# Routing ahead of the expert passes: row and gate arithmetic on GpSimd, row scaling inside the first pass, filler matmuls ahead of the gather

**Trace summary.** The page is one execution under the profiler, slowest core; times in us unless marked ns, Lnnn a source line. Parts: engine busy times, 40 slices in busy tenths (PEclk is TensorE's granted clock), DMA queues, the critical chain, the costliest instruction groups (busy, mean ns, idle before and its releaser), DMA issues.

```text
span 1560.7 us, 21656 instructions
## 1 busy us (share of the span) xinstructions
PE 1514.2 (97%) x7897; PEld 1320.2 (85%) x7897; DVE 1228.0 (79%) x1055; ACT 997.2 (64%) x1018; POOL 158.6 (10%) x209
## 2 busy tenths in 40 slices
PE   7999999999998979999999999999999999999996
PEld 7989999999998968888888888888888888888884
DVE  4787755544498678888888888888888888888888
ACT  5855333333485367777777777777778777777773
POOL 1036200001113229100000000000000000000002
PEclk9999999999999989999999999999999999999998
DMA  6243999344133449999999999999999999999994
GB/s 194 88 135 109 281 305 275 95 146 138 55 115 108 153 152 399 385 368 384 367 366 391 361 369 373 372 368 373 380 363 383 369 369 374 381 356 372 379 364 150
DMA packets 243921, 447.40 MB, mean 287 GB/s; under 512 B 8966, under 2 KB 94022, under 8 KB 243872
## 3 DMA queue, kind: packets, MB, share of 16 engines
q1 hardware_dynamic: 239296, 436.17, 78.2%
q0 software_dynamic: 2960, 9.73, 2.0%
q10 hardware_dynamic: 1615, 0.85, 0.2%
HBM read 421.60 MB, written 25.12 MB: 286 GB/s over the span
## 4 chain that ended last, share of the span: by engine, by line
PE 66%; DVE 2%; ACT 1%; issue 0%; DVEq 0%; ACTq 0%
PE ps L1591 21%; PE ps L1593 21%; PE ps L1592 21%; PE ps L1931 2%; PE ps L1921 0%; DVE scratch L1180 0%; DVE y L1182 0%; PE ps L1815 0%; ACT hn L997 0%; DVE yt L1573 0%; PE ps L1788 0%; DVE w_lo L512 0%; PE ps L1674 0%; DVE yt L1543 0%; ACT x_hi L933 0%
## 5 line engine op out<-in xcount | busy, mean ns | idle before, releaser
L524 DVE TENSOR_TENSOR w_lo<-raw,w_hi 128x2048 fp32r<-128x2048 f32 x336 | 769.8, 2293 | 126.5 <-ACT w_hi L519 124.8
L519 ACT ACTIVATE w_hi<-raw 128x2048 fp32r<-128x2048 f32 x336 | 643.5, 1915 | 132.1 <-PE ps L1593 132.1
L1591 PE MATMUL ps<-w_hi,xg_hi 128*128 128x512 f32 x896 | 355.3, 397 | 3.1 <-DVE xg_lo L1501 3.1
L1592 PE MATMUL ps<-w_lo,xg_hi 128*128 128x512 f32 x896 | 354.2, 395 | 0.0
L1593 PE MATMUL ps<-w_hi,xg_lo 128*128 128x512 f32 x896 | 354.1, 395 | 0.0
L1591 PEld LDWEIGHTS ps<-w_hi,xg_hi 128*128 128x128 f32 x896 | 168.9, 189 | 43.0 <-DVE xg_lo L1501 3.3
L1593 PEld LDWEIGHTS ps<-w_hi,xg_lo 128*128 128x128 f32 x896 | 168.9, 189 | 40.3
L1592 PEld LDWEIGHTS ps<-w_lo,xg_hi 128*128 128x128 f32 x896 | 169.1, 189 | 39.6
L1591 PE MATMUL ps<-x_hi,w_hi 128*128 128x336 f32 x580 | 188.8, 326 | 10.1 <-DVE x_lo L1126 3.9
L1593 PE MATMUL ps<-x_hi,w_lo 128*128 128x336 f32 x580 | 186.2, 321 | 0.0
L1592 PE MATMUL ps<-x_lo,w_hi 128*128 128x336 f32 x580 | 186.1, 321 | 0.0
(11 more groups left out here) (276 smaller groups left out, 1863.7 us busy)
## 6 DMA issues: line engine op xcount, KB each, us to landing
raw<-in_moe_w_gate_dram SPq DMA_DIRECT2D x112, 1024.0 KB, 7.5
raw<-in_moe_w_up_dram SPq DMA_DIRECT2D x112, 1024.0 KB, 7.8
raw<-in_moe_w_down_dram SPq DMA_DIRECT2D x112, 1024.0 KB, 7.4
raw<-in_w_in_dram SPq DMA_DIRECT2D x11, 1024.0 KB, 5.1
raw<-in_ffn_w_gate_dram SPq DMA_DIRECT2D x11, 1024.0 KB, 6.0
raw<-in_ffn_w_up_dram SPq DMA_DIRECT2D x11, 1024.0 KB, 6.4
raw<-in_w_out_dram SPq DMA_DIRECT2D x8, 1024.0 KB, 5.1
obuf<-ones SPq DMA_DIRECT2D x15, 512.0 KB, 7.9
```

The lines of the kernel that those rows point to most:

```text
L519: nc.scalar.activation(hi, r, ACT.Copy).then_inc(hi_done, 1)
L524: nc.vector.tensor_tensor(lo, r, hi.bitcast(F32), ALU.subtract).then_inc(lo_done, 1)
L1591: nc.tensor.matmul(out, a_hi, b_hi, start=start, stop=False)
L1592: nc.tensor.matmul(out, a_hi, b_lo, start=False, stop=False)
```

**Old kernel.**

- median of 3 runs: 1562.29 us (1561.85 to 1566.26)
- the profiled execution's own time: 1562.58 us
- its span, first to last instruction: 1560.7 us
- mean granted TensorE clock: 0.988
- busy: TensorE, VectorE, ScalarE, GpSimd: 1514.2, 1228.0, 997.2, 158.6 us
- the routing, end of the rank matmuls to the start of pass 0: 555.0 to 570.6 us
- the expert passes: from 570.6 us to about 1541 us

**Task.**

```python
def _moe(x, router_w, wg, wu, wd):
    b, t, d = x.shape
    xf = x.reshape(b * t, d)
    logits = (xf @ router_w).astype(jnp.float32)
    top_val, top_idx = lax.top_k(logits, TOP_K)
    gates = jax.nn.softmax(top_val, axis=-1)
    combine = jnp.sum(jax.nn.one_hot(top_idx, N_EXPERTS, dtype=jnp.float32) * gates[..., None], axis=1)
    y = jnp.zeros((b * t, d), jnp.float32)
    for e in range(N_EXPERTS):
        y = y + combine[:, e:e + 1] * _swiglu(xf, wg[e], wu[e], wd[e]).astype(jnp.float32)
    return y.astype(x.dtype).reshape(b, t, d)
```

**Change tried.**

1. VectorE makes `sel` before the gate difference and copies the rank sums from PSUM to `ranks_sb`. Rows, `cnt`, `jump` and `row_i` are computed by GpSimd from that copy, in 27 linked instructions (reductions become folds of three adds and a copy); so are the output rows and the gates' arrangement, behind the scatters. VectorE keeps three gate operations.
2. ScalarE loads Exp's table with a dummy ahead of its wait for the gate difference. The three scalings `hs` move into pass 0, one each behind slots 5, 8 and 11; pass 0 is written out ahead of ScalarE's loop. GpSimd's scatters wait for all three as before.
3. `gathered_hi` and `gathered_lo` are split by half: the first half behind slot 0, the second behind slot 1.
4. TensorE runs twelve fp32 128x128 matmuls into bank 6 ahead of its wait for `hn` and `sel`.
5. SyncE waits for `x_rows` and loads `xs` behind the load of slot 16 and the store of `o`, in place of behind slot 10.

```diff
+    WARM_ROUTE = 12
+    ROWS_AT = (5, 8, 11)
...
                         sp.dma_start(dst, src).then_inc(landed[n % RAW], 16)
-                        if i == gate_slot(2):
+                        if i == gate_slot(3):
+
+                            sp.wait_ge(o_done, p * 2 + 2)
+                            sp.dma_start(obuf_chunks[ds(p, 1)].rearrange("a p d -> p (a d)"), o[:]
+                                         ).then_inc(o_stored, 16)
 
                             sp.wait_ge(x_rows, 1)
                             sp.wait_ge(gather_done, p * 2 + 2)
                             sp.dma_start(xs[:], xg_chunks[ds(p + 1, 1)].rearrange("a p d -> p (a d)")
                                          ).then_inc(x_in, 16)
-                        if i == gate_slot(3):
-
-                            sp.wait_ge(o_done, p * 2 + 2)
-                            sp.dma_start(obuf_chunks[ds(p, 1)].rearrange("a p d -> p (a d)"), o[:]
-                                         ).then_inc(o_stored, 16)
...
+            def fold_experts(x, out):
+
+                for n in (4, 2, 1):
+                    link(nc.gpsimd.tensor_tensor(x[:, :, 0:n], x[:, :, 0:n], x[:, :, n:2 * n], ALU.add))
+                link(nc.gpsimd.tensor_copy(out, x[:, :, 0]))
+
+            def pick_expert(out, values):
+                link(nc.gpsimd.tensor_tensor(prod[:].rearrange("p (t k) e -> p t k e", t=3), hot2[:], values, ALU.mult))
+                fold_experts(prod, out[:].rearrange("p t k -> p (t k)"))
+
+            pool.wait_ge(ranks_copied, 1)
+            pick_expert(rank, ranks_sb[0:TT, 0:3].unsqueeze(2).broadcast_to([TT, 3, 2, NE]))
+            link(nc.gpsimd.tensor_copy(cnt[:], ranks_sb[:, 3, :]))
...
+            pick_expert(jump, key_e[0:TT].unsqueeze(1).unsqueeze(1).broadcast_to([TT, 3, 2, NE]))
...
+            link(nc.gpsimd.tensor_tensor(row[:], row[:], jump[:], ALU.add))
+            nc.gpsimd.tensor_copy(row_i[:], row[:]).then_inc(rows_done, 1)
+
             pool.wait_ge(filled, 16 * (2 * CHUNKS + 1))
             pool.wait_ge(hn_scaled, 3)
             pool.wait_ge(rows_done, 1)
...
+            nc.scalar.activation(table_load[:, 1:2], ones[0:1, 0:1], ACT.Exp)
             act.wait_ge(gap_done, 1)
-            for t in range(3):
-                act.wait_ge(hn_done, 3 + t + 1)
-                nc.scalar.activation(hs[:, t, :], hn[:, t, :], ACT.Copy, scale=nt[0:TT, t, 1:2]).then_inc(hn_scaled, 1)
             nc.scalar.activation(gt[:, :, 1], gt[:, :, 0], ACT.Exp).then_inc(exp_done, 1)
...
                 for i in range(ES):
                     split_hi_pass(act, p, i)
-                    if i == 0:
-                        gathered_hi(p)
+                    if i < 2:
+                        gathered_hi(p, i)
                     else:
                         after(i - 2)
-
-            with act.Fori(0, NE) as p:
+                    if i in rows_at:
+
+                        t = rows_at.index(i)
+                        act.wait_ge(hn_done, 3 + t + 1)
+                        nc.scalar.activation(hs[:, t, :], hn[:, t, :], ACT.Copy, scale=nt[0:TT, t, 1:2]
+                                             ).then_inc(hn_scaled, 1)
+
+            expert_pass(0, ROWS_AT)
+            with act.Fori(1, NE) as p:
                 expert_pass(p)
...
-            link(nc.vector.tensor_tensor(gt[:, :, 0], top[:, :, 1], top[:, :, 0], ALU.subtract))
-            nc.vector.tensor_tensor(gt[:, :, 0], gt[:, :, 0], nt[0:TT, :, 1], ALU.mult).then_inc(gap_done, 1)
...
+            link(nc.vector.tensor_tensor(gt[:, :, 0], top[:, :, 1], top[:, :, 0], ALU.subtract))
+            nc.vector.tensor_tensor(gt[:, :, 0], gt[:, :, 0], nt[0:TT, :, 1], ALU.mult).then_inc(gap_done, 1)
+            nc.vector.tensor_copy(ranks_sb[:].rearrange("p t e -> p (t e)"), ps[:, 7, 0:4 * NE]).then_inc(ranks_copied, 1)
...
-            def gathered_lo(p):
-                for i, x in enumerate((X0, X1)):
-                    dve.wait_ge(xg_hi_done, p * 2 + (i + 1))
...
+            def gathered_lo(p, i):
+                dve.wait_ge(xg_hi_done, p * 2 + (i + 1))
...
-            def keep_busy(n):
+            def keep_busy(n, bank=7):
                 for _ in range(n):
-                    nc.tensor.matmul(ps[:, 7, 0:P], ident[:], ones[:], start=True, stop=True)
+                    nc.tensor.matmul(ps[:, bank, 0:P], ident[:], ones[:], start=True, stop=True)
...
+            keep_busy(WARM_ROUTE, 6)
             pe.wait_ge(hn_done, 6)
             pe.wait_ge(sel_ready, 3)
```

More of the change, by code:

```diff
@@ L230, in hybrid_trunk @@
         hot = sb("hot", [TT, 4, NE], F32, moe)
-        prod = sb("prod", [TT, 3, 2, NE], F32, moe)
+        prod = sb("prod", [TT, 6, NE], F32, moe)
+        ranks_sb = sb("ranks_sb", [P, 4, NE], F32, moe)
         rank = sb("rank", [TT, 3, 2], F32, moe)
@@ L732, in fold @@
                 link(nc.gpsimd.tensor_tensor(out, x[:, :, 0], x[:, :, 1], ALU.add))
+            def fold_experts(x, out):
[8 more added lines that the diff above has]
+            link(nc.gpsimd.tensor_copy(cnt[:], ranks_sb[:, 3, :]))
+            for c, out in enumerate((extra, key_e)):
+                link(nc.gpsimd.tensor_scalar(out[:], cnt[:], float(P * (c + 1)), None, ALU.is_gt))
+            link(nc.gpsimd.tensor_tensor(extra[:], extra[:], key_e[:], ALU.add))
+            link(nc.gpsimd.tensor_tensor(before_e[:], extra[:].unsqueeze(1).broadcast_to([P, NE, NE]), earlier_e[:],
+                                         ALU.mult))
+            fold_experts(before_e, key_e[:])
+            link(nc.gpsimd.tensor_scalar(key_e[:], key_e[:], float(P), None, ALU.mult))
+            link(nc.gpsimd.tensor_tensor(key_e[:], key_e[:], extra_base[:], ALU.add))
+            pick_expert(jump, key_e[0:TT].unsqueeze(1).unsqueeze(1).broadcast_to([TT, 3, 2, NE]))
+            link(nc.gpsimd.tensor_scalar(row[:], rank[:], P - 0.5, None, ALU.is_gt))
+            link(nc.gpsimd.tensor_tensor(jump[:], jump[:], row[:], ALU.mult))
+            link(nc.gpsimd.tensor_tensor(jump[:], jump[:], rank[:], ALU.add))
+            link(nc.gpsimd.tensor_scalar(row[:], top_f[:], float(P), None, ALU.mult))
+            link(nc.gpsimd.tensor_tensor(row[:], row[:], jump[:], ALU.add))
+            nc.gpsimd.tensor_copy(row_i[:], row[:]).then_inc(rows_done, 1)
             pool.wait_ge(filled, 16 * (2 * CHUNKS + 1))
@@ L774, in gather_outputs @@
                     in_offset=bass.IndirectOffsetOnAxis(ap=out_row_i[:, i, t:t + 1], axis=0)).then_inc(done, 16)
-            pool.wait_ge(out_rows_done, 1)
+            pool.wait_ge(gates_done, 1)
+            first_row, gap, step_up = row[:, :, 0], last_pos[:], early_gate[:]
+            link(nc.gpsimd.tensor_tensor(gap, first_row, row[:, :, 1], ALU.subtract))
+            for i, under in enumerate((ALU.is_lt, ALU.is_ge)):
+                link(nc.gpsimd.tensor_scalar(lower[:, i, :], gap, 0.0, None, under))
+            link(nc.gpsimd.tensor_tensor(step_up, gap, lower[:, 0, :], ALU.mult))
+            link(nc.gpsimd.tensor_tensor(out_row[:, 0, :], row[:, :, 1], step_up, ALU.add))
+            link(nc.gpsimd.tensor_tensor(out_row[:, 1, :], first_row, step_up, ALU.subtract))
+            for i in (0, 1):
+                link(nc.gpsimd.tensor_tensor(out_gate[:, i, :], lower[:, i, :], gt[:, :, 2], ALU.mult))
+                link(nc.gpsimd.tensor_tensor(part_gate[:, i, :], lower[:, 1 - i, :], gt[:, :, 3], ALU.mult))
+            link(nc.gpsimd.tensor_tensor(out_gate[:], out_gate[:], part_gate[:], ALU.add))
+            link(nc.gpsimd.tensor_scalar(out_row[:], out_row[:], float(P), None, ALU.add))
+            link(nc.gpsimd.tensor_copy(out_row_i[:], out_row[:]))
+            pool.sem_inc(out_rows_done, 1)
             link(nc.gpsimd.tensor_scalar(last_base[:], eids_f[0:TT, 6:7], -float(P), -float(P * NE), ALU.mult, ALU.add))
@@ L1006, in _, with gathered_hi @@
             token_squares(og[:, 0], [(t, 1) for t in range(3)], lambda t, i: act.wait_ge(evac, GROUP[("htok", t, 1)] + 1), hn_sq)
+            nc.scalar.activation(table_load[:, 1:2], ones[0:1, 0:1], ACT.Exp)
             act.wait_ge(gap_done, 1)
[L1009 to L1011 removed]
             nc.scalar.activation(gt[:, :, 1], gt[:, :, 0], ACT.Exp).then_inc(exp_done, 1)
[L1014 to L1019 removed]
+            def gathered_hi(p, i):
+                act.wait_ge(gather_done, p * 2 + (i + 1))
+                nc.scalar.activation(xg_hi[:, 4 * i:4 * i + 4, :], (X0, X1)[i].rearrange("p (k s) -> p k s", k=4), ACT.Copy
+                                     ).then_inc(xg_hi_done, 1)
             def out_copy(p):
@@ L1042, in after @@
                         out_copy(p)
-                nc.scalar.activation(table_load[:], ones[0:1, 0:1], ACT.Silu)
+                nc.scalar.activation(table_load[:, 0:1], ones[0:1, 0:1], ACT.Silu)
                 for i in range(ES):
                     split_hi_pass(act, p, i)
-                    if i == 0:
-                        gathered_hi(p)
+                    if i < 2:
+                        gathered_hi(p, i)
```

(18 more changed lines are left out.)

12 lines of the change are left out of this document (4 added, 8 removed).

**Effect.** About level: a run takes 0.44% more time than it did.

Five runs of the changed kernel have a median of 1571.14 us (1569.62 to 1572.89), five of the kernel before 1564.21. The ratio is 1.0044, 95% interval 1.0030 to 1.0057: 6.9 us slower (4.7 to 8.9). The forecast was 6.8 us more: 5.0 gained, 11.8 lost.

A forecast was written before the change was run, and what follows sets the result against it. The expert passes were taken to go at TensorE's pace. From the median 1562.29 us, 5.0 gained against 10.2 (stall) and 1.6 (clock) lost, 6.8 more, gave 1569.1 us; range 1560.5 to 1574.5.

The forecast's parts named there:

- `sel` and the start of pass 0: Routing into pass 0: earlier `sel` and freer ScalarE and VectorE start slot 1 at 570.0, not 575.03; gain 5.0 us.
- Matmuls ahead of the gather: TensorE before the gather: twelve fp32 matmuls cost 0 to 0.5 us, taken as 0; no gain taken, at most 1.7.
- Row arithmetic on GpSimd: GpSimd after the rank copy: 27 linked instructions give the rows at 582, needed at 597, so hidden by 15 us.
- Scalings in the pass: ScalarE in pass 0: three scalings of 1.08 us delay it 0 to 0.3, taken as 0; the third ends at 596.9.
- The order on SyncE: SyncE behind load 16: late scatters put `x_rows` at 615.1 and hold slot 17's load; TensorE stalls 10.2 us.
- The clock behind it: TensorE at slot 17: the idle stretch lowers the clock, costing another 1.6 us (0 to 3.2).
- The bounds of the stall: Slot 17 of pass 0: ready at 618.3, 2.3 us late, at best; at 632, 16 late, at worst.
- The fit of the Trainium skill: Scatter landing: 2.0 us plus bytes over 436 GB/s estimates 3.1 us, making the sum 3.0 lower; measured rows were used instead.
- a covered wait: Rival at SyncE: `x_rows` within 9 us of the third scaling, the whole 5.0 gain remains, 1557.3 us; chance 0.09.
- Quick scatters: Rival at GpSimd's scatters: short issues and landings, a stall of 2 to 6 us eats the gain, 1562.5; chance 0.20.
- A full split before each issue: Rival at GpSimd: each of six scatter issues waits a full `w_lo`, the last starts 6.3 us later, 1575.4; chance 0.09.
- The unwon start: Rival at pass 0: slot 1 starts near 575 after all, only the loss remains, 1573 to 1574 us; chance 0.07.

The follow-up runs named there:

- e3: The changed kernel with the three scalings back ahead of pass 0, SyncE's wait still behind load 16: 0.5 us below the kernel before (ratio 0.9997).
- e6: As e1, but ScalarE and VectorE take both gather halves behind slot 0: 0.6 us below the kernel before (ratio 0.9996).
- e4: As e1, but without the matmuls ahead of the gather: 4.8 us below the kernel before (ratio 0.9969).
- e2: The changed kernel with the scalings behind slots 2, 5 and 8 in place of 5, 8 and 11: 2.2 us above the kernel before (ratio 1.0014).
- e1: The changed kernel with SyncE's wait for `x_rows` and load of `xs` behind load 28 in place of 16: 3.9 us below the kernel before (ratio 0.9975).
- e8: The changed kernel with SyncE's wait and load of `xs` behind load 22 in place of 16: 4.5 us below the kernel before (ratio 0.9971).
- b1: The kernel before, with only SyncE's wait for `x_rows` and load of `xs` moved from behind load 10 to behind load 28: +0.6 us (ratio 1.0004).
- e10: The changed kernel with each token tile's two scatters waiting for that tile's own scaling only: 0.9 us above the kernel before (ratio 1.0006).
- e5: As e1, but with 20 matmuls ahead of the gather in place of 12: 4.2 us below the kernel before (ratio 0.9973).
- e9: As e5, with ScalarE's `w_hi` of slot 0 moved ahead of its wait for the gate difference: 5.5 us below the kernel before (ratio 0.9965).

**Why the prediction was right.**

By its own steps, with 2.16 us added to its moments for the later start of this execution:

- *`sel` and the start of pass 0.* Gain 5.0 forecast, 5.1 measured. The gather started at 562.12 (559.96 + 2.16). ScalarE's first split started at 563.92 (561.9 + 2.16 = 564.06). e3 and e6 show what it consists of: ScalarE free of the scalings 4.2, the halves apart 2.15 (each measured with the other in place, so they overlap).
- *Matmuls ahead of the gather.* No gain taken, none that the runs can tell (e4). They did move the clock's fall from ahead of the gather into it.
- *Row arithmetic on GpSimd.* Forecast 582 (584.2), measured 585.15, with 14.88 us to spare. That the mean of 1.13 gave the right sum is in part luck: the instructions were either 0.2 to 0.3 or 2.1 to 2.3 us long, and the same 27 took 22.7 us here, 20.3 in e2 and 11.9 in e3, by how many met one of VectorE's splits. One that did, a split and below it GpSimd's instruction, which ends 0.06 behind it:

```profile
569.14 2.29 DVE L528 TENSOR_TENSOR w_lo<-raw,w_hi 128x2048 fp32r<-128x2048 f32 x1 [0.40 <-ACT w_hi L523]
```

```profile
569.17 2.32 POOL L757 TENSOR_TENSOR key_e<-key_e,extra_base 128x8 f32<-128x8 f32 x1
```

The Trainium skill, "SBUF — State Buffer", section "SBUF: two separate sides", has a VectorE operation with two SBUF inputs and a GpSimd operation that reads SBUF exclude one another for a whole instruction. The trace agrees: the split reads `raw` and `w_hi`, and the short instruction lasted 2.32 us beside it.
- *Scalings in the pass.* Third one done at 599.1 forecast, 599.13 measured (1.14 each, not 1.08). No idle TensorE from them: from slot 1 to the end of slot 16 it took 46.3 us where it took 46.0 before, inside the forecast's 0 to 0.3.
- *The order on SyncE.* Issues: 12.1 forecast, 12.23. Last start: 611.2 forecast, 612.27; the 1.1 are the 0.9 between the third scaling and the first scatter's start, which the prediction left out. Landing 6.1 forecast, 5.85. From load 17's issue to `w_hi` 6.4 forecast, 6.06. Idle stretch 10.2 forecast, 10.70.
- *The clock behind it.* The term that was furthest off for its size: 1.6 forecast from eight matmuls, 2.4 measured from twelve (5.24 us less 2.8), inside its stated 0 to 3.2.
- *The bounds of the stall.* Both leave out the 1.3 us for the 512 KB of `xs` that the sum itself counts. With it they are 3.5 and 17 us; the measured 10.7 lies inside either way.
- *The fit of the Trainium skill* ("DMA: Bandwidth & Descriptors", section "Anatomy of one DMA — SWDGE (gpsimd) path"), taken from the issue's start, would have had the last scatter land in 3.1 us, an estimate; with SyncE's queue dry it was 5.85. Of these 2.49 are the issue instruction itself, and the 3.36 behind its end are near the fit. For the time from the start the rows of the gathers were the better guide.

The sum by the profile is 10.7 + 2.4 - 5.1 = 8.0 us; with the 2.16 that lie ahead of the change it makes 10.2 of the 10.4 between the two spans. The timed runs say 6.9 (4.7 to 8.9). That this is within 0.1 of the forecast's 6.8 is luck: its terms fell 1.2 short of those of the profile, and the interval is 4 us wide. The mechanism isn't luck, as every wait that it named is there, in its place and order.

The rivals: a covered wait is refuted by the 19.6 us on SyncE. Quick scatters, with 8.65 us between first and last issue, are refuted by the 12.23. A full split before each issue would have put the last one 18.4 us behind the third scaling; it came 13.1 behind. The unwon start is refuted by slot 1 at 572.09. That SyncE's wait is the cause is shown by e1, e8 and b1 together; that its length sets the idle stretch is shown by e2 and e10.

**What to carry to other kernels.**

A wait in an in-order queue delays everything behind it, not just the transfer it guards. When work is moved off the front, follow its last result to every queue that waits for it, and move those waits as well: here five us of gain at slot 1 were hidden under a loss of thirteen, and one line's move brought most of them back (3.9 us timed, 1.9 to 5.9). Compare the time of the waited-for event with the last moment at which the transfer behind the wait may leave, which is its use less landing and splits. In the change that was 618.4 less 6.06 and 4.23, about 608; the event came at 618.1.

**What the runs showed of the hardware.**

- The landing of an indirect scatter of 112 rows of 4 KB went with what else the DMA queues held: 5.85 us from its start with SyncE's queue dry, 8.5 and 8.8 where loads were still landing (e2, e10), 9.2 to 10.4 beside a steady stream (the other nine profiles). Making it earlier also made it slower, which cost 2.7 to 3 us of what e2 and e10 were to give.
- GpSimd's small instructions took 0.2 to 0.3 us free and 2.1 to 2.3 where they met one of VectorE's 2.29 us splits. So the same 27 took between 11.9 (e3) and 22.7 us (the change).
- Twelve filler matmuls (2.92 us) and then 2.2 us of idleness did not hold the clock: it was full until 562 and fell in the gather. Where it was already low ahead of the fillers (e1, e5), it rose to full at about 559.1 and 559.5 while they ran, and the gather ran at full clock (5.52 us). Twenty with only 0.38 us of idleness behind them (e9) kept it full throughout.
- After 10.7 us of idleness TensorE worked 5.2 us at 1.2 GHz, after 6.0 us 6.0, after 2.4 us some 3.3.
